# Loading the next set's decays in the round that reads this set's

## The diff under test

The two loads of a set's decays leave round `ptr`. Those of set 0 are issued at the start of the phase. Those of every later set are issued in round `dec` of the set before, after a wait for the same signal as in the kernel before: TensorE's end of `dec` of that set. The tiles, the signals, the loads' sizes and all other work stay as they are; the loads of the sample tile stay in `ptr`.

```diff
+            def dec_issue(e, G):
+                if G:
+                    e.wait_ge(s_ap.sem, s_ap.at("dec", G - 1))
+                e.dma_start(out=decR[0:3, :, :], in_=gcd_p[0:3, 4 * G:4 * G + 4, :]).then_inc(s_dec[0].sem, s_dec[0].up(G, n=16))
+                e.dma_start(out=decL[3:6, :, :], in_=gcd_p[3:6, 4 * G:4 * G + 4, :]).then_inc(s_dec[1].sem, s_dec[1].up(G, n=16))
+
             @block.sync
             def _(e):
                 e.wait_ge(s_ag.sem, s_ag.at("ones"))
+                dec_issue(e, 0)
                 for r in R2:
                     head_sync(e, r)
+                    if r[0] == "dec" and r != ("dec", 7, 3):
+
+                        dec_issue(e, 4 * r[1] + r[2] + 1)
                     if r[0] == "ptr":
                         h, g = r[1:]
-                        G = 4 * h + g
-                        if G:
-                            e.wait_ge(s_ap.sem, s_ap.at("dec", G - 1))
-                        e.dma_start(out=decR[0:3, :, :], in_=gcd_p[0:3, 16 * h + 4 * g:16 * h + 4 * g + 4, :]).then_inc(s_dec[0].sem, s_dec[0].up(G, n=16))
-                        e.dma_start(out=decL[3:6, :, :], in_=gcd_p[3:6, 16 * h + 4 * g:16 * h + 4 * g + 4, :]).then_inc(s_dec[1].sem, s_dec[1].up(G, n=16))
                         if g == 0:
```

## The computation

```python
gcum = jnp.cumsum(g, axis=-1)
decay = jnp.exp(jnp.where(incl, gcum[..., :, None] - gcum[..., None, :], -jnp.inf))
kb = k * beta[..., None]
m = jnp.where(strict, jnp.einsum("bnhik,bnhjk->bnhij", kb, k) * decay, 0.0)
tinv = lax.linalg.triangular_solve(eye + m, eye, left_side=True, lower=True, unit_diagonal=True)
a_qk = jnp.einsum("bnhik,bnhjk->bnhij", q, k) * decay
def step(s, xs):                       # one chunk after another
    u = u0_c - einsum("bhck,bhkv->bhcv", w_c, s)
    o = einsum("bhck,bhkv->bhcv", qd_c, s) + einsum("bhij,bhjv->bhiv", aqk_c, u)
    s = s * gl_c + einsum("bhck,bhcv->bhkv", kd_c, u)
```

## Where the time went without the edit

| | before |
|---|---|
| median of 3 runs | 1730.79 us (1726.76 to 1731.07) |
| profiled execution | 1724.75 us |
| span of its slowest core, core 3 | 1723.0 us (all cores 1702.0 to 1723.0) |
| TensorE (PE) busy | 1172.8 us, 68% |
| VectorE (DVE) busy | 960.3 us, 56% |
| ScalarE (ACT) busy | 757.8 us, 44% |
| GpSimd (POOL) busy | 296.4 us, 17% |
| mean granted TensorE clock, core 3 | 0.832 of full speed |

### One profiled run, no edit

The page is one execution under the profiler, slowest core; times in us unless marked ns, Lnnn a source line. Parts: engine busy times, 40 slices in busy tenths (PEclk is TensorE's granted clock), DMA queues, the critical chain, the costliest instruction groups (busy, mean ns, idle before and its releaser), DMA issues. The chain is left out here.

```text
span 1723.0 us, 28695 instructions; the slowest of 8 cores (1702.0 to 1723.0 us)
## 1 busy us (share of the span) xinstructions
PE 1172.8 (68%) x8126; PEld 650.5 (38%) x8126; DVE 960.3 (56%) x1957; ACT 757.8 (44%) x1547; POOL 296.4 (17%) x382
## 2 busy tenths in 40 slices
PE   2472927668664679677777578678678687455995
PEld 0231503334332345344444345344344444242442
DVE  0139582254765466567466566576576676363554
ACT  0022220233236476466476466475466566240332
POOL 2001121100000131031031121031131122110333
PEclk9676969879777799889889889898989888566998
DMA  9940517844221212201212101111101204803243
GB/s 144 141 61 14 61 25 100 115 74 79 32 49 30 57 16 40 64 15 29 63 17 39 51 15 31 61 27 28 64 16 27 65 3 62 185 2 125 103 161 126
DMA packets 56682, 104.24 MB, mean 60 GB/s; under 512 B 29720, under 2 KB 39384, under 8 KB 51928
## 3 DMA queue, kind: packets, MB, share of 16 engines
q0 software_dynamic: 23872, 58.86, 22.2%
q1 hardware_dynamic: 32664, 43.56, 8.2%
HBM read 139.97 MB, written 21.28 MB: 94 GB/s over the span
## 5 line engine op out<-in xcount | busy, mean ns | idle before, releaser
L400 PE MATMUL ps<-xT,wsl 128*128 128x512 bf16 (+2 forms) x3008 | 656.4, 368 | 92.2 <-DMA xT<-xt 38.5
L400 PEld LDWEIGHTS ps<-xT,wsl 128*128 128x128 bf16 x3008 | 269.9, 106 | 326.6 <-issue 171.4
L535 DVE SCALAR_TENSOR_TENSOR acc<-pre,pv_sb,acc 128x512 f32<-128x512 f32 x240 | 190.9, 795 | 26.6 <-POOL pre L576 10.7
L1552 ACT CAST Qb<-ps 128x512 bf16<-128x512 f32 x192 | 112.0, 583 | 116.9 <-PE ps L1406 115.8
L1083 DVE SCALAR_TENSOR_TENSOR mixT<-ubuf,pvh,mixT 128x1024 f32<-128x1024 f32 x120 | 153.2, 1277 | 0.2
L1746 PE MATMUL ps<-xT,mixT 128*128 128x512 bf16 x576 | 127.2, 385 | 2.4 <-PEq L1202 2.4
L1629 DVE TENSOR_TENSOR Yb<-ps,Yb 128x512 bf16<-128x512 f32 x128 | 87.8, 686 | 61.5 <-PE ps L1424 55.9
L1579 ACT ACTIVATE ubf<-ps,btk 128x128 bf16<-128x128 f32 x136 | 49.9, 367 | 160.8 <-PE ps L1494 160.7
L1665 DVE SCALAR_TENSOR_TENSOR Sb<-Sf,glb,ps 128x128 bf16<-128x128 f32 x120 | 41.1, 343 | 101.0 <-PE ps L1508 81.0
L1548 ACT CAST Pb<-ps 128x512 bf16<-128x512 f32 x160 | 94.9, 593 | 0.2 <-PE ps L1413 0.2
L386 POOL DMA_DIRECT2D wsl<-w x61 | 34.9, 573 | 347.0 <-PE ps L400 263.0
(11 more groups left out here) (280 smaller groups left out, 2017.7 us busy)
## 6 DMA issues: line engine op xcount, KB each, us to landing
wsl<-w POOLq DMA_DIRECT2D x61, 512.0 KB, 6.5
xr<-xown SPq DMA_DIRECT2D x9, 1024.0 KB, 7.7
y<-yo SPq DMA_DIRECT2D x9, 1024.0 KB, 4.7
Ss<-sdelta SPq DMA_DIRECT2D x8, 1024.0 KB, 5.0
odelta_s<-Ss SPq DMA_DIRECT2D x8, 1024.0 KB, 4.0
xT<-w_out POOLq DMA_DIRECT2D x16, 512.0 KB, 12.1
xT<-xt POOLq DMA_DIRECT2D x3, 2048.0 KB, 59.9
kvc<-ck POOLq DMA_DIRECT2D x8, 512.0 KB, 7.1
```

The source lines that it names most:

```text
L400: m = e.matmul(out=ps[bank][:, 0:n], lhsT=wt[:, k, :], rhs=xT[:, k, c0:c0 + n], start=k == 0, stop=k == 15)
L535: e.scalar_tensor_tensor(out=acc[n % 2][:], in0=pre[n % 2][:, t_:t_ + 512], scalar=qw, in1=acc[n % 2][:], op0=ALU.mult, op1=ALU.add).then_inc(
L1552: e.copy(out=Qb[k % 2][:], in_=v3(ps[1][:, 0:512])).then_inc(s_aa.sem, s_aa.up("Q", G, k))
```

## Measured

Change in run time: -3.0%.

The changed kernel took 1677.3 us, the kernel before 1728.8 us in the runs beside it: a ratio of 0.970, 95% interval 0.967 to 0.973, 51.5 us less. Ratios leave out the runs in which the cores of one die had a lower clock than the others. The profiled execution took 1677.16 us, its cores 1649.7 to 1675.4 us.

What follows compares the result with a forecast made beforehand. TensorE's in-order queue was taken to set the second phase's pace. Six waits (31 us) plus 15 us of the seventh make 46, less 3 given back: net about 43 us, 1731 to 1688 us, range 1674 to 1704.

Steps and rivals of the forecast that it cites:

- What bound the kernel there: Second phase: TensorE's in-order queue sets the pace; its costliest single wait, for `decL` in round `dec`, is 49.4 us in seven.
- Six waits of about 5.1 us, 31 us whole: TensorE's waits for the decays in round `dec`, all but the seventh: claimed to go whole, saving 31 us.
- 15 us of the last head's 18.7: Seventh wait for the decays: 15 us counted as saved; next set's load and GpSimd's use of `Ss` may come late.
- 0.5 us given back in each of seven places, 3 us: Short waits of the scan partly return, as VectorE and ScalarE lose catch-up time in the stalls: 3 us against the gain.
- 43 us forecast: Net gain claimed for the whole kernel, from 1731 to 1688 us.
- The way to the other side: Earlier wait for `dec` delays SyncE's stores and state loads, 7 us in seven heads: about 1734 us; slower given 0.03.

## Review

### Why the prediction was right

**What bound the kernel there: right, and the main cause.** I said that once a head SyncE's queue stands still in front of the load of the decays: it stores a state, waits until the store has landed, reloads it, and only then sends the third set's decays, which TensorE is waiting for. That is the main cause of the measured gain of 51.5 us (1728.8 to 1677.3): seven waits of TensorE, 49.4 us on core 3, fell to 0.3 us. With the loads of those seven sets alone moved ahead of the store, the time from the first decay round to the last matmul fell from 1127.3 to 1081.4 us on the mean of the cores, as with the whole change (1079.7). With 24 other loads moved and those seven left, it stayed at 1129.5 us. And with every load in its old place, but the wait for the store put behind the load, it fell to 1086.1 us. So it is not the lead of a whole set that pays: in the other sets the old place was early enough. What pays is that no wait for something else stands in front.

The Trainium skill, page "DMA: Bandwidth & Descriptors", section "Anatomy of one DMA — SWDGE (gpsimd) path", says that the engines that move the data wait on no semaphore; a wait takes place in the engine that issues the transfer, before it is sent. The section is about transfers that GpSimd issues; for SyncE's queue the trace of before agrees: the reload left 4.47 us after the issue of the store (722.51 to 726.98), when that had landed, and the loads behind it 0.43 us later.

**Six waits of about 5.1 us, 31 us whole: right.** With the early load of the third set in heads 1 to 6 alone, the time from the first decay round to the last matmul fell by 30.5 us on the mean of the cores.

**15 us of the last head's 18.7: right, with its reasons.** I had counted 3.7 us as lost there, because the state's reload would come too late for GpSimd, and the last set's load stands behind it. Moving the third set's load in that head too was worth 15.4 us of a wait of 19.9 us on the mean of the cores. In the changed kernel GpSimd waited for the reloaded state in the last head of every core (5.38 us on core 3) and in no other head, which held up its work for the last set, and TensorE waited 2.66 us for the result on core 3. With only the third sets' loads moved, TensorE waited 2.7 us there on the mean of the cores and 1.3 us for the last set's load; with the last head's load left in its place 0.2 us and nothing. These are 3.8 of the 4.5 us that are missing.

**0.5 us given back in each of seven places, 3 us: too small, and the clock was left out.** These are the terms that were mis-sized; that they cancelled is luck. Over the stretch with the first six waits, from the first decay round to the second of the last head, TensorE's waits for the decays fell by 31.4 us on the mean of eight cores, and its other waits rose by 7.6 us (177.1 to 184.7), 5.2 of them for VectorE and 2.7 for ScalarE: the pauses had let both catch up more than I allowed. They did not come back where I looked: the short waits of the scan that I had named took 31.9 us before and 32.0 after in this stretch, and 3.9 us came in front of the transposes of the scan's output (14.2 to 18.1). But TensorE's busy time for the same matmuls fell by 8.1 us (652.9 to 644.8), while its granted clock rose from 0.89 to 0.91. After a pause of 5.76 us four matmuls of 512 columns had taken 1.89 us at a granted clock of 0.50; with no pause in front they take 1.04 us at 1.00. The two nearly cancelled, so that the stretch fell by 30.8 us, about the wait itself. No run took the one away without the other, so how much of the returned waits comes from the faster matmuls stays open.

**43 us forecast, 51.5 measured; 1677.3 us lie in the range of 1674 to 1704.** 47.6 us of it lie in the stretch that the change acts on, on the mean of the cores: 30.8 in the stretch with the first six waits and 16.8 from there to the last matmul. The two profiled executions, too, are 47.6 us apart (1724.75 and 1677.16). The other 4 us are not explained by the change; they are within the spread of the kernel before, whose four runs took 1722.7 to 1731.1 us.

**The way to the other side did not come about.** I had feared that the earlier wait in SyncE's queue would hold stores and state loads back by 7 us a head. In the changed kernel the store of the state was followed by its reload 5.4 us later (700.83 to 706.21), 4.5 us before, and GpSimd, which uses the reloaded state first, waited for it in the last head alone.

### What to carry to other kernels

Where an engine waits for a small load, look at what the issuing queue did just before: a store, a wait for its landing and a reload of the same buffer in front of it are a wait for the load's reader too. It is enough to put the load ahead of that wait, and only the loads that stand behind such a wait need to move: with the load issued right behind the store, ahead of the wait, 41.2 us were gained, with a whole set's lead 47.6. In six of the seven places a pause on TensorE was worth its length (30.8 us for 31.4): what the other engines took back, the clock gave. In the seventh it was worth 15.4 of 19.9 us, in part because the reload behind the load in the same queue then came too late for GpSimd.

### What the runs showed of the hardware

- The clock fell in a pause of 5.76 us, the first of the seven waits in the kernel before (core 3). TensorE had 2.4 GHz in the stretch ahead of it, in which it was 85% busy; in the pause and in the stretch behind it the mean granted clock was 0.72 and 0.69, so a part of each was at 1.2 GHz; columns: us, TensorE busy, weight loads, VectorE, ScalarE, GpSimd, granted clock, DMA share, GB/s.

```profile
717.00:726.40 9.40, 7.95 (x60) 4.11 (x59) 8.16 (x15) 6.09 (x20) 0.00 (x0) 1.00 0.28 114
726.40:732.10 5.70, 0.00 (x1) 0.00 (x0) 0.49 (x2) 0.50 (x2) 0.00 (x0) 0.72 0.52 185
732.10:741.00 8.90, 6.93 (x57) 4.55 (x58) 5.20 (x12) 4.33 (x8) 1.31 (x2) 0.69 0.00 1
```

- A load of 3 KB that was issued behind a store of a megabyte on the same queue was there in 3.45 us (core 3, with the reload put behind the load). In the kernel before, while the weights of the output projection and the reload of the state filled the DMA engines (share 1.04 from 1476 to 1494.7 us, transfers counted whole where they start), the same load took 11 us (1483.61 to 1494.75), and the store ahead of it 9.8 us to land (1472.90 to 1482.72) in place of 4.5. So both parts of the last, longest wait are longer there.
- Cores with the same program entered the second phase up to 30 us apart in one run, and which core is the slowest changed with it: core 3 was the last to enter and the slowest before (573.6 and 1723.0 us), and the first to enter and the fastest after (551.9 and 1649.7 us).
